# Sixteen x transposes in one go, six pairs of split weights, and raw buffers in the dead residual rows

## The chip, the cores and the metric

One core of one Trainium2 chip runs the whole layer. The metric is device microseconds of one execution. The kernel before took 2453.9 us, the median of three runs (2450.39 to 2454.22). The engines are TensorE (PE in the rows; PEld is its weight load), VectorE (DVE), ScalarE (ACT), GpSimd (POOL) and SyncE (SP), which issues DMAs.

## The reference

One decoder layer in float32 on 1024 tokens of 1024 channels: RMS norm, an attention and pooling mix with a residual add, RMS norm, then a mixture of experts, and a last RMS norm. The change concerns the mixture of experts:

```python
logits = hf @ w_router + b_router                       # 32 experts, top 4 of each token
gates = softmax(top_vals)
gu = xb @ w_gate_up[e] + b_gate_up[e]                   # xb: the tokens of one expert, 1024 -> 2048
gate, up = minimum(gu[:, :D], 7.0), clip(gu[:, D:], -7.0, 7.0)
act = gate * sigmoid(1.702 * gate) * (up + 1.0)
y = act @ w_down[e] + b_down[e]                         # 1024 -> 1024
out = segment_sum(y * gate_of_token, token)             # back to the token rows
```

## The kernel before

The layer is five functions, one after the other: project, attend, project_out, route, experts, and then combine. project_out leaves the residual rows in x2 (eight tiles of 128 tokens, 32 KB a partition) and the normed rows in DRAM (h_rows). route makes the gates and a table of blocks: a block is up to 160 tokens of one expert, and here there are 32 of them, so one for each expert. It also loads the first six weight chunks.

experts runs a loop over the blocks on all five engines at once; semaphores alone order them. A block has 12 weight chunks of 1 MB. Chunks 0 to 7 are gate and up in turn (256 output columns each, GU = 8), chunks 8 to 11 are quarters of w_down. A product of two float32 matrices is made from high and low parts: weights w are split into w_hi (ScalarE, a rounding copy, line 1198) and w_lo (VectorE, w minus w_hi, line 1285), the tokens into x_s (high and low), the activations into a_s.

- SyncE loads chunk n into raw[n % 6] once w_lo of chunk n-6 is made (lines 1081 to 1098).
- ScalarE and VectorE run through steps c = 1 to 12 of a block. In step c they split chunk c+3 (AHEAD = SPLIT - 1; SPLIT = 4 pairs of buffers), which must wait until TensorE has finished chunk c-1. Behind it come the block's own operations, in the order of the code: halves (ScalarE reads half of the product and adds the bias, line 1218), sums (VectorE adds the other half and clamps, lines 1327 to 1332), the sigmoid (line 1251), swiglu, a_high, a_low.
- TensorE runs chunk 0 to 7 (function chunk, lines 1428 and 1430) and then down for chunks 8 to 11 (lines 1443 to 1455). Chunk c waits for the sums of chunk c-2, whose bank it writes. If a block has more than 128 tokens (wide), the products are 160 columns wide, and each down chunk has twelve more matmuls for the 32 extra rows; otherwise (narrow) 128 columns and none.
- The token rows of the next block are gathered from h_rows by GpSimd (gather, line 1123: one indirect DMA for 128 rows, one for 32), transposed by TensorE (line 1412) into two banks xt, and split by x_high and x_low (lines 1203 and 1308). The sixteen transposes stand in two groups: twelve (channel groups 0 and 1) after the first down chunk, four (group 2) after the second. Group 2 reuses the bank of group 0 and so waits for x_low of group 0 (line 1407).
- The row indices come from a small product, token_list, after chunk 2, and the reductions in indices, in VectorE's step 4. GpSimd gathers after product 1 of the block.
- At the end of a block ScalarE scales the result into y_ext and y_main (y_take, lines 1227 and 1229), and GpSimd adds them to acc_rows in DRAM with two indirect DMAs (scatter, line 1136). Chunk 1 of the next block writes the bank that y_ext is read from, so it waits for that read (line 1424). In ScalarE's last step the order is: split, halves of chunk 0 of the next block, y_take of the second half.
- At the start of experts the down bias goes into x2 (line 1344), and GpSimd stores x2 as the first value of acc_rows (lines 1154 and 1157). From then on x2 is not used until combine.

Of the kernel before, what the change touches and what calls it, by code (L numbers as in the profile page):

```python
# [16 lines left out]
F32 = mybir.dt.float32  # L17
# [35 lines left out]
SPLIT = 4  # L53
# [7 lines left out]
def hybrid_moe_kernel(nc, x, g_mix, w_in, pool_w, pool_scale, w_out, g_moe, w_router, b_router,  # L61
# [6 lines left out]
    with ExitStack() as keep:  # L68
# [765 lines left out]
def route(nc, k, w_gate_up, w_down, b_gate_up, b_down, raw, raw_in):  # L834


    with ExitStack() as c:
# [177 lines left out]
def experts(nc, k, w_gate_up, w_down, h_rows, acc_rows, raw, raw_in):  # L1015

    with ExitStack() as c:
# [9 lines left out]
        gate = [sb(f"gate{i}", [P, MC, SLOTS]) for i in range(2)]  # L1027
        sig = [sb(f"sig{i}", [P, MC, SLOTS]) for i in range(2)]
        up = [sb(f"up{i}", [P, MC, SLOTS]) for i in range(2)]
        glu = [sb(f"glu{i}", [P, MC, SLOTS]) for i in range(2)]  # L1030
        y_main, y_ext = sb("y_main", [P, D]), sb("y_ext", [EXT, D])
# [10 lines left out]
        LIST = 480  # L1042
        lists = xt[1][:, LIST:LIST + 16].rearrange("p (s n) -> p s n", s=2)
        x2, gT = k["x2"], y_main[0:E_, :]
# [8 lines left out]
        b_gu_ok, gt_full, gt_ok, bias_full, x2_ok, acc_in = (  # L1053
            sem(n) for n in ("b_gu_ok", "gt_full", "gt_ok", "bias_full3", "x2_ok", "acc_in"))
# [12 lines left out]
        ACC_STORES = TT + 2  # L1067
# [7 lines left out]
        with nc.Block() as block:  # L1075

            @block.sync
            def _(sp):
# [22 lines left out]
            def _(pool):  # L1101
# [18 lines left out]
                def gather(turn):  # L1120
                    until(idx_ok, turn)
                    for s, n in enumerate(SEG):
                        nc.gpsimd.indirect_dma_start(  # L1123
                            out=rows[s][:], out_offset=None, in_=h_rows,
                            in_offset=bass.IndirectOffsetOnAxis(ap=idx_next[0:n, s:s + 1], axis=0)).then_inc(rows_in, 16)
# [19 lines left out]
                pool.sem_inc(y_free, 1)  # L1145
# [3 lines left out]
                gather(1)  # L1149
                columns(expert_of(1), 1)  # L1150
                take_list()
                for t in range(TT):
                    until(x2_ok, 2 * t + 2)
                    pool.dma_start(acc_rows[t * P:(t + 1) * P, :], x2[:, t, :]).then_inc(acc_in, 16)
                for a in range(T, ROWS, P):
                    n = min(P, ROWS - a)
                    pool.dma_start(acc_rows[a:a + n, :], x2[0:n, 0, :]).then_inc(acc_in, 16)
                until(acc_in, 16 * ACC_STORES)

                def product(b, j):  # L1160

                    until(sig_ok, PC * b + j + 1)
                    nc.gpsimd.tensor_tensor(sig[j % 2][:], gate[j % 2][:], sig[j % 2][:], ALU.mult).then_inc(pre_ok, 1)  # L1163

                def body(b, last):
                    for j in range(1, PC):
                        product(b, j)
                        if j == 1 and not last:
                            gather(b + 2)
# [7 lines left out]
                    if not last:  # L1177
                        product(b + 1, 0)
                    until(y_out, 32 * b + 32)
                    pool.sem_inc(y_free, 1)  # L1180
                    if not last:
                        take_list()

                product(0, 0)
# [5 lines left out]
            def _(act):  # L1190
# [9 lines left out]
                def x_high(turn, g):  # L1200
                    n, ko = XG[g], sum(XG[:g])
                    act.wait_ge(xt_full, XGS * turn + g + 1)
                    nc.scalar.activation(x_s[:, ko:ko + n, 0, :], xt[g % 2][:, 0:n * SLOTS].rearrange("p (k t) -> p k t", k=n),  # L1203
                                         ACT.Copy).then_inc(x_hi_ok, 1)

                def a_high(b, j):
                    act.wait_ge(glu_ok, PC * b + j + 1)
                    nc.scalar.activation(a_s[:, MC * j:MC * j + MC, 0, :], glu[j % 2][:], ACT.Copy).then_inc(a_hi_ok, 1)  # L1208
# [29 lines left out]
                for c_ in range(2, SPLIT):  # L1238
                    hi(0, c_, True)
                halves(0, 0)  # L1240

                def body(b, last):
                    for c_ in range(1, CHUNKS + 1):
# [5 lines left out]
                        if c_ < GU and c_ % 2 == 1:  # L1249
                            act.wait_ge(gate_ok, PC * b + j + 1)  # L1250
                            nc.scalar.activation(sig[j % 2][:], gate[j % 2][:], ACT.Sigmoid, scale=ALPHA).then_inc(sig_ok, 1)  # L1251
# [24 lines left out]
            def _(dve):  # L1276
# [28 lines left out]
                def x_low(turn, g):  # L1305
                    n, ko = XG[g], sum(XG[:g])
                    dve.wait_ge(x_hi_ok, XGS * turn + g + 1)
                    nc.vector.tensor_tensor(x_s[:, ko:ko + n, 1, :], xt[g % 2][:, 0:n * SLOTS].rearrange("p (k t) -> p k t", k=n),  # L1308
                                            x_s[:, ko:ko + n, 0, :].bitcast(F32), ALU.subtract).then_inc(x_lo_ok, 1)

                def swiglu(b, j):
                    dve.wait_ge(up_ok, PC * b + j + 1)
                    dve.wait_ge(pre_ok, PC * b + j + 1)
                    nc.vector.scalar_tensor_tensor(glu[j % 2][:], up[j % 2][:], 1.0, sig[j % 2][:], ALU.add,  # L1314
                                                   ALU.mult).then_inc(glu_ok, 1)

                def a_low(b, j):
                    dve.wait_ge(a_hi_ok, PC * b + j + 1)
                    nc.vector.tensor_tensor(a_s[:, MC * j:MC * j + MC, 1, :], glu[j % 2][:],
# [29 lines left out]
                for c_ in range(2, SPLIT):  # L1349
                    lo(0, c_, True)  # L1350
                sums(0, 0)

                def body(b, last):
                    for c_ in range(1, CHUNKS + 1):
# [16 lines left out]
                        if not last:  # L1371
                            if c_ == 4:
                                indices(b + 2)
                            if c_ == GU:
                                x_low(b + 1, 0)
                                x_low(b + 1, 1)
                            if c_ == GU + 1:
                                x_low(b + 1, 2)
# [8 lines left out]
            def _(pe):  # L1387
# [15 lines left out]
                def x_transposes(turn, groups):  # L1403
                    if groups[0] == 0:
                        pe.wait_ge(rows_in, 32 * turn + 32)
                    else:
                        pe.wait_ge(x_lo_ok, XGS * turn + 1)
                    for s, rows_n in enumerate(SEG):
                        for g in groups:
                            n, ko = XG[g], sum(XG[:g])  # L1410
                            for i in range(n):
                                ins = nc.tensor.transpose(xt[g % 2][:, i * SLOTS + s * P:i * SLOTS + s * P + rows_n],  # L1412
                                                          rows[s][:, (ko + i) * P:(ko + i + 1) * P],
                                                          k["ident"][0:rows_n, 0:rows_n])
# [56 lines left out]
                x_transposes(0, (0, 1))  # L1471
                x_transposes(0, (2,))
# [4 lines left out]
                def block_products(b, last, width):  # L1477
                    ext = width > P
                    for c_ in range(1, GU):
                        chunk(b, c_, width)  # L1480
                        if c_ == 2 and not last:
# [6 lines left out]
                    if not last:  # L1488
                        x_transposes(b + 1, (2,))
# [89 lines left out]
```

## Time and profile before

| | us |
|---|---|
| median of three runs | 2453.9 |
| the profiled execution | 2451.07 |
| its span | 2449.4 |
| TensorE busy | 2239.6 (91%) |
| VectorE busy | 1714.4 (70%) |
| ScalarE busy | 1403.9 (57%) |
| GpSimd busy | 576.3 (24%) |

The span is the time from the first to the last instruction of the profiled execution. Busy time counts executing instructions only. Matmuls overlap at their ends, so that a row of them has a start-to-start time that is shorter than the duration shown. "idle before" names what an engine waited for last.

### The profile page before, as it was taken

What the parts mean: (1) busy time and instruction counts of PE and PEld (TensorE: products, weight loads), DVE (VectorE), ACT (ScalarE), POOL (GpSimd) and SP (SyncE); (2) the same over time, 40 slices, a digit from 0 to 9 for tenths busy, and PEclk for the clock granted to TensorE, in tenths of its full rate; (3) what the DMA queues carried; (4) which work ended last, traced back from release to release, by engine and by line L of the source; (5) the groups of instructions that cost most, each with busy time, mean ns of one, the idle gap of its engine ahead of it and who ended that gap; (6) DMA issues with size and microseconds to landing.
All of it is one profiled execution on the core that took longest, in us unless ns stands there. A gap on an engine that the chain in (4) does not pass through costs nothing. (4 is left out here: it accounts for less than half of the span.)

```text
span 2449.4 us, 41754 instructions
## 1 busy us (share of the span) xinstructions
PE 2239.6 (91%) x14022; PEld 1915.6 (78%) x14023; DVE 1714.4 (70%) x2055; ACT 1403.9 (57%) x1840; POOL 576.3 (24%) x599
## 2 busy tenths in 40 slices
PE   7979999889699999999999999999999999999993
PEld 5758777678388888887888888888888888888882
DVE  4236866843576788787777787788787787777882
ACT  5133533421156777666766676677676676666762
POOL 0021211100122233322222333323233322232330
PEclk9977678689599999999999999999999999999997
DMA  4010000040677899788887797988787987777874
GB/s 133 9 35 18 17 0 0 10 164 35 215 240 232 257 287 285 240 257 244 274 248 233 236 285 235 283 273 274 246 276 234 284 279 244 233 239 233 275 218 157
DMA packets 371790, 486.15 MB, mean 198 GB/s; under 512 B 12193, under 2 KB 287137, under 8 KB 371713
## 3 DMA queue, kind: packets, MB, share of 16 engines
q1 hardware_dynamic: 358112, 438.75, 56.0%
q0 software_dynamic: 13632, 46.80, 7.6%
q8 instruction: 28, 0.46, 0.1%
q14 instruction: 18, 0.14, 0.0%
HBM read 450.65 MB, written 34.87 MB: 198 GB/s over the span
## 5 line engine op out<-in xcount | busy, mean ns | idle before, releaser
L1285 DVE TENSOR_TENSOR w_lo<-raw,w_hi 128x2048 fp32r<-128x2048 f32 x384 | 896.4, 2335 | 310.8 <-ACT w_hi L1198 303.5
L1428 PE MATMUL mm<-x_s,w_hi 128*128 128x320 f32 (+1 forms) x4096 | 1020.3, 342 | 34.6 <-ACT y_ext L1227 32.4
L1430 PE MATMUL mm<-x_s,w_lo 128*128 128x160 f32 (+1 forms) x4096 | 940.6, 230 | 0.0
L1198 ACT ACTIVATE w_hi<-raw 128x2048 fp32r<-128x2048 f32 x384 | 733.2, 1910 | 144.9 <-PE mm L1455 84.4
L1428 PEld LDWEIGHTS mm<-x_s,w_hi 128*128 128x128 f32 x4096 | 771.4, 188 | 44.1 <-ACT y_ext L1227 38.3
L1430 PEld LDWEIGHTS mm<-x_s,w_lo 128*128 128x128 f32 x4096 | 783.8, 191 | 1.2
L1218 ACT ACTIVATE half<-mm,b_gu 128x160 f32<-128x160 f32 x512 | 188.6, 388 | 166.2 <-PE mm L1430 164.9
L1136 POOL DMA_INDIRECT acc_rows<-y_main,idx_cur x32 | 52.2, 1632 | 778.9 <-ACT y_main L1229 778.9
L1163 POOL TENSOR_TENSOR sig<-gate,sig 128x320 f32<-128x320 f32 x128 | 197.6, 1550 | 130.1 <-ACT sig L1251 130.1
L1443 PE MATMUL dn<-w_hi,a_s 128*128 128x512 f32 x512 | 217.2, 424 | 0.0
L1444 PE MATMUL dn<-w_hi,a_s 128*128 128x512 f32 x512 | 209.0, 408 | 0.0
L1445 PE MATMUL dn<-w_lo,a_s 128*128 128x512 f32 x512 | 206.5, 403 | 0.0
L1123 POOL DMA_INDIRECT rows<-h_rows,idx_next x64 | 141.8, 2215 | 187.1 <-DVE idx_next L1303 165.5
L1208 ACT ACTIVATE a_s<-glu 128x320 fp32r<-128x320 f32 x128 | 60.2, 470 | 124.2 <-DVE glu L1314 124.2
L1445 PEld LDWEIGHTS dn<-w_lo,a_s 128*128 128x128 f32 x512 | 101.3, 198 | 24.0
L1443 PEld LDWEIGHTS dn<-w_hi,a_s 128*128 128x128 f32 x512 | 100.3, 196 | 23.5
L1412 PEld LDWEIGHTS xt<-ident,rows 32*128 32x128 f32 (+1 forms) x512 | 50.8, 142 | 85.3 <-DVE x_s L1308 48.2
L1444 PEld LDWEIGHTS dn<-w_hi,a_s 128*128 128x128 f32 x512 | 100.5, 196 | 18.8
L1412 PE MATMUL xt<-ident,rows 32*128 32x32 f32 (+1 forms) x512 | 65.3, 258 | 52.2 <-DVE x_s L1308 40.8
L436 ACT ACTIVATE wT<-tp 128x512 fp32r<-128x512 f32 (+3 forms) x96 | 43.9, 489 | 117.9 <-PE tp L605 117.9
L1203 ACT ACTIVATE x_s<-xt 128x480 fp32r<-128x480 f32 (+1 forms) x96 | 46.7, 521 | 109.3 <-PE xt L1412 109.3
L538 DVE TENSOR_TENSOR_SCAN stay<-stay 128x128 f32<-128x128 f32 (+7 forms) x64 | 89.1, 1392 | 24.7 <-POOL stay L478 24.5
(229 smaller groups left out, 3177.8 us busy)
## 6 DMA issues: line engine op xcount, KB each, us to landing
raw<-in_w_gate_up SPq DMA_DIRECT2D x256, 1024.0 KB, 5.4
raw<-in_w_down SPq DMA_DIRECT2D x128, 1024.0 KB, 5.5
h_rows<-H SPq DMA_DIRECT2D x9, 512.0 KB, 2.6
acc_rows<-x POOLq DMA_DIRECT2D x9, 512.0 KB, 2.9
X<-in_x SPq DMA_DIRECT2D x8, 512.0 KB, 6.6
w_qk<-in_w_in SPq DMA_DIRECT2D x8, 512.0 KB, 4.7
w_raw<-in_w_out SPq DMA_DIRECT2D x8, 512.0 KB, 4.8
x<-in_x SPq DMA_DIRECT2D x8, 512.0 KB, 9.5
```

The costliest lines, as they stand in the source:

```text
L538: nc.vector.tensor_tensor_scan(chain, chain, chain, 1.0, ALU.mult, ALU.bypass).then_inc(scan_ok, 1)
L1123: nc.gpsimd.indirect_dma_start(out=rows[s][:], out_offset=None, in_=h_rows, in_offset=bass.IndirectOffsetOnAxis(ap=idx_next[0:n, s:s + 1], ...
L1163: nc.gpsimd.tensor_tensor(sig[j % 2][:], gate[j % 2][:], sig[j % 2][:], ALU.mult).then_inc(pre_ok, 1)
L1198: nc.scalar.activation(w_hi[c_ % SPLIT][:], raw[c_ % RAW][:], ACT.Copy).then_inc(hi_done, 1)
L1218: nc.scalar.activation(half[c_ % 2][:, m, :], mm[:, MC * (c_ % 2) + m, SLOTS:2 * SLOTS], ACT.Identity, bias=b_gu[:, col:col + 1]).then_inc ...
L1285: nc.vector.tensor_tensor(w_lo[c_ % SPLIT][:], raw[c_ % RAW][:], w_hi[c_ % SPLIT][:].bitcast(F32), ALU.subtract).then_inc(lo_done, 1)
L1412: ins = nc.tensor.transpose(xt[g % 2][:, i * SLOTS + s * P:i * SLOTS + s * P + rows_n], rows[s][:, (ko + i) * P:(ko + i + 1) * P], k["iden ...
L1428: nc.tensor.matmul(dst[:, :, 0:width], hi_[:, ko, m * P:(m + 1) * P], x_s[:, ko, :, 0:width], start=ko == 0, stop=False)
L1430: ins = nc.tensor.matmul(dst[:, 0, 0:width], lo_[:, ko, m * P:(m + 1) * P], x_s[:, ko, 0, 0:width], start=False, stop=ko == KO - 1)
L1443: nc.tensor.matmul(dn[n][:], high, hi_[:, ko % 4, :], start=ko == 0, stop=False)
L1444: nc.tensor.matmul(dn[n][:], low, hi_[:, ko % 4, :], start=False, stop=False)
L1445: ins = nc.tensor.matmul(dn[n][:], high, lo_[:, ko % 4, :], start=False, stop=ko == KO - 1)
```

## The change

Four things are changed in experts, and one in route.

- SPLIT is 6 and AHEAD therefore 5. The space comes from x2: of the six raw buffers only three are their own, the others are x2's tiles 0 to 5; y_main and y_ext are x2's tiles 6 and 7; gate, sig, up and glu are parts of one tile, which also holds the transposed gates (gT) at the start.
- As x2 must first be stored, route loads only raw 0 to 2; SyncE loads raw 3 to 5 in experts after the ten stores have landed. ScalarE and VectorE split chunks 0 to 3 before the first sums (FIRST_SPLIT), and 4 and 5 behind.
- The sixteen x transposes stand together after the first down chunk. Group 2 has columns 320 to 479 of the first two mm banks in place of xt[0]. x_high and x_low of all groups follow in step 8.
- On ScalarE y_take of the second half comes before halves of the next block's chunk 0.
- The token list comes after chunk 1, the indices in step 3; the gather of 128 rows after product 1, that of 32 after product 2. Product 0 of a block is in its own turn of GpSimd's loop, with the wait for the scatter of the block before and the copy of the list behind it.

```diff
-SPLIT = 4
+OWN_RAW = 3
+SPLIT = 6
+FIRST_SPLIT = 4
...
-            raw = [moe.enter_context(nc.sbuf_tensor(f"raw{i}", [P, KO, CC], F32)) for i in range(RAW)]
+            raw = [part(f"raw{i}", [P, KO, CC])[:] for i in range(OWN_RAW)]
+            for i in range(RAW - OWN_RAW):
+                raw.append(k["x2"][:, 2 * i:2 * i + 2, :].rearrange("p t d -> p (t d)").rearrange("p (k n) -> p k n", k=KO))
...
-                for c_ in range(RAW):
+                for c_ in range(OWN_RAW):
                     sp.dma_start(raw[c_][:], chunk_source(w_gate_up, w_down, c_, 0)).then_inc(raw_in[c_], 16)
...
+        x_cols = [xt[0][:, 0:3 * SLOTS].rearrange("p (k t) -> p k t", k=3),
+                  xt[1][:, 0:3 * SLOTS].rearrange("p (k t) -> p k t", k=3),
+                  mm[:, 0:2, 2 * SLOTS:3 * SLOTS]]
...
+                sp.wait_ge(y_out, OUT_AHEAD)
+                e = expert_of(0)
+                for c_ in range(OWN_RAW, RAW):
+                    sp.dma_start(raw_of(c_), chunk_source(w_gate_up, w_down, c_, e)).then_inc(raw_in[c_], 16)
...
                 def body(b, last):
-                    for j in range(1, PC):
+                    for j in range(PC):
                         product(b, j)
-                        if j == 1 and not last:
-                            gather(b + 2)
+                        if j == 0:
+                            until(y_out, OUT_AHEAD + 32 * b)
+                            pool.sem_inc(y_free, 1)
+                            take_list()
+                        elif j <= len(SEG) and not last:
+                            gather(b + 2, j - 1)
+                        if j == len(SEG) and not last:
                             columns(expert_of(b + 2), b + 2)
...
-                for c_ in range(2, SPLIT):
+                for c_ in range(2, FIRST_SPLIT):
                     hi(0, c_, True)
                 halves(0, 0)
+                for c_ in range(FIRST_SPLIT, SPLIT):
+                    hi(0, c_, True)
...
                             if c_ == GU:
-                                x_high(b + 1, 0)
-                                x_high(b + 1, 1)
-                            if c_ == GU + 1:
-                                x_high(b + 1, 2)
+                                for g in range(XGS):
+                                    x_high(b + 1, g)
...
                         if c_ == CHUNKS:
+                            y_take(b, 1)
                             if not last:
                                 halves(b + 1, 0)
-                            y_take(b, 1)
...
-                            if c_ == 4:
+                            if c_ == 3:
                                 indices(b + 2)
...
-                def x_transposes(turn, groups):
-                    if groups[0] == 0:
-                        pe.wait_ge(rows_in, 32 * turn + 32)
-                    else:
-                        pe.wait_ge(x_lo_ok, XGS * turn + 1)
+                def x_transposes(turn):
+                    pe.wait_ge(rows_in, 32 * turn + 32)
+                    pe.wait_ge(sum_ok, GU * turn + SUM_AHEAD - 1)
...
-                        if c_ == 2 and not last:
+                        if c_ == 1 and not last:
                             token_list(b + 2)
                     early, late = range(4, 6), range(6, 8)
                     down(b, GU, range(4), ext)
                     if not last:
-                        x_transposes(b + 1, (0, 1))
+                        x_transposes(b + 1)
                     down(b, GU + 1, range(4), ext)
-                    if not last:
-                        x_transposes(b + 1, (2,))
```

## Rows read from the trace of the kernel before

**Rows 1.** The page: busy us, share of the span, instructions.
```profile
PE 2239.6 (91%) x14022; PEld 1915.6 (78%) x14023; DVE 1714.4 (70%) x2055; ACT 1403.9 (57%) x1840; POOL 576.3 (24%) x599
```
**Rows 2.** Waits of TensorE: engine, tile, line, awaited: us, times, longest.
```profile
PE xt L1412 <- DVE x_s L1308: 40.8, 18, 2.7
PE mm L1428 <- ACT y_ext L1227: 32.4, 31, 1.0
PE xt L1412 <- DMA rows<-h_rows,idx_next: 11.3, 17, 1.0
PE mm L1428 <- DVE w_lo L1285: 1.1, 1, 1.1
```
**Rows 3.** Timeline of TensorE: start, us, engine, line, what [idle before].
```profile
883.68 1.36 PE L1412 MATMUL xt<-ident,rows 128*128 128x128 f32 x12 [0.21 <-DMA rows<-h_rows,idx_next]
890.39 0.68 PE L1412 MATMUL xt<-ident,rows 128*128 128x128 f32 x4 [2.37 <-DVE x_s L1308]
903.50 0.38 PE L1428 MATMUL mm<-x_s,w_hi 128*128 128x256 f32 x1 [1.04 <-ACT y_ext L1227]
...
934.35 1.36 PE L1412 MATMUL xt<-ident,rows 128*128 128x128 f32 x12 [1.05 <-DMA rows<-h_rows,idx_next]
```
**Rows 4.** The same, down matmuls of two narrow blocks and what follows them.
```profile
842.74 0.50 PE L1443 MATMUL dn<-w_hi,a_s 128*128 128x512 f32 x1
...
848.39 0.30 PE L1428 MATMUL mm<-x_s,w_hi 128*128 128x320 f32 x1
...
891.00 0.51 PE L1443 MATMUL dn<-w_hi,a_s 128*128 128x512 f32 x1
...
893.35 0.63 PE L1444 MATMUL dn<-w_hi,a_s 128*128 128x512 f32 x1
...
898.22 0.30 PE L1428 MATMUL mm<-x_s,w_hi 128*128 128x320 f32 x1
```
**Rows 5.** Stretches: us, busy of each engine, granted clock, DMA share, GB/s.
```profile
891.00:898.30 7.30, 7.30 (x27) 5.82 (x26) 4.75 (x3) 3.50 (x3) 0.00 (x0) 0.77 0.97 304
...
831.70:880.50 48.80, 44.65 (x339) 41.26 (x338) 40.93 (x44) 36.54 (x45) 16.13 (x15) 1.00 0.93 289
880.50:930.30 49.80, 46.17 (x338) 42.32 (x337) 40.57 (x43) 36.55 (x45) 14.53 (x14) 0.97 0.88 275
1222.00:1281.00 59.00, 57.95 (x386) 49.04 (x385) 44.36 (x46) 37.06 (x46) 15.31 (x13) 1.00 0.81 248
...
1070.00:1080.00 10.00, 10.00 (x92) 9.95 (x91) 9.87 (x11) 6.85 (x10) 3.25 (x3) 1.00 1.04 344
```
**Rows 6.** Timeline of ScalarE at the end of a narrow block.
```profile
1058.14 1.89 ACT L1198 ACTIVATE w_hi<-raw 128x2048 fp32r<-128x2048 f32 x1
1059.94 0.37 ACT L1218 ACTIVATE half<-mm,b_gu 128x160 f32<-128x160 f32 x1
...
1060.93 0.66 ACT L1227 ACTIVATE y_ext<-mm,gate_cur 32x512 f32<-32x512 f32 x1
```
**Rows 7.** Timeline of VectorE: steps 1 and 3, and step 11.
```profile
1015.22 2.29 DVE L1285 TENSOR_TENSOR w_lo<-raw,w_hi 128x2048 fp32r<-128x2048 f32 x1 [3.60 <-ACT w_hi L1198]
...
1024.94 1.17 DVE L1319 TENSOR_TENSOR a_s<-glu,a_s 128x320 fp32r<-128x320 f32 x1
...
1057.22 2.29 DVE L1285 TENSOR_TENSOR w_lo<-raw,w_hi 128x2048 fp32r<-128x2048 f32 x1 [3.15 <-ACT w_hi L1198]
```
**Rows 8.** GpSimd's second gather; landings of gathers (1030:1042), of raw loads (830:1230).
```profile
1034.02 2.93 POOL L1123 DMA_INDIRECT rows<-h_rows,idx_next  x1 [0.30 <-issue]
...
DMA to landing us min/median/max: 7.5/7.7/7.8
...
DMA to landing us min/median/max: 4.9/5.4/7.6
```
**Rows 9.** The start: landings of the last two stores (line 1157); TensorE's chunk 3.
```profile
DMA to landing us min/median/max: 4.7/4.8/4.8
...
694.32 0.42 PE L1428 MATMUL mm<-x_s,w_hi 128*128 128x320 f32 x1
```

More of the change, by code:

```diff
@@ L1026, in experts @@
         half = [sb(f"half{i}", [P, MC, SLOTS]) for i in range(2)]
[L1027 to L1031, printed above, removed]
+        pieces = sb("pieces", [P, 8, MC * SLOTS])
+        gate, sig, up, glu = ([pieces[:, 2 * n + i, :].rearrange("p (m s) -> p m s", m=MC) for i in range(2)] for n in range(4))
+        x2 = k["x2"]
+        gT = pieces[0:E_].rearrange("p n s -> p (n s)")[:, 0:T]
+        y_main, y_ext = x2[:, TT - 2, :], x2[0:EXT, TT - 1, :]
         neg_slot = sb("neg_slot", [P, SLOTS], BF16)
@@ L1052, in experts @@
         xt_full, x_hi_ok, x_lo_ok = sem("xt_full"), sem("x_hi_ok"), sem("x_lo_ok")
-        b_gu_ok, gt_full, gt_ok, bias_full, x2_ok, acc_in = (
-            sem(n) for n in ("b_gu_ok", "gt_full", "gt_ok", "bias_full3", "x2_ok", "acc_in"))
+        b_gu_ok, gt_full, gt_ok, bias_full, x2_ok = (
+            sem(n) for n in ("b_gu_ok", "gt_full", "gt_ok", "bias_full3", "x2_ok"))
         ext_read, y_ok, y_out, y_free = (sem(n) for n in ("ext_read", "y_ok", "y_out", "y_free"))
@@ L1066, in experts @@
         EXT_AHEAD = 2
-        ACC_STORES = TT + 2
+        OUT_AHEAD = 16 * (TT + 2)
         def last_block(eng):
@@ L1118, in columns, with gather @@
                                             ALU.add).then_inc(rank_ok, 1)
-                def gather(turn):
+                def gather(turn, s):
                     until(idx_ok, turn)
[L1122 to L1125, printed above, removed]
+                    nc.gpsimd.indirect_dma_start(
+                        out=rows[s][:], out_offset=None, in_=h_rows,
+                        in_offset=bass.IndirectOffsetOnAxis(ap=idx_next[0:SEG[s], s:s + 1], axis=0)).then_inc(rows_in, 16)
                 def bias_gu(e):
@@ L1176, in body @@
                         scatter(buf, s)
-                    if not last:
[L1178 to L1184, printed above, removed]
+                    if last:
+                        until(y_out, OUT_AHEAD + 32 * b + 32)
                 with pool.Fori(0, final) as b:
@@ L1202, in x_high @@
                     act.wait_ge(xt_full, XGS * turn + g + 1)
-                    nc.scalar.activation(x_s[:, ko:ko + n, 0, :], xt[g % 2][:, 0:n * SLOTS].rearrange("p (k t) -> p k t", k=n),
+                    nc.scalar.activation(x_s[:, ko:ko + n, 0, :], x_cols[g],
                                          ACT.Copy).then_inc(x_hi_ok, 1)
@@ L1250, in body @@
                             act.wait_ge(gate_ok, PC * b + j + 1)
-                            nc.scalar.activation(sig[j % 2][:], gate[j % 2][:], ACT.Sigmoid, scale=ALPHA).then_inc(sig_ok, 1)
+                            nc.scalar.activation(sig[j % 2], gate[j % 2], ACT.Sigmoid, scale=ALPHA).then_inc(sig_ok, 1)
                             if j:
@@ L1348, in _ @@
                 one_hot(2)
-                for c_ in range(2, SPLIT):
+                for c_ in range(2, FIRST_SPLIT):
                     lo(0, c_, True)
                 sums(0, 0)
+                for c_ in range(FIRST_SPLIT, SPLIT):
+                    lo(0, c_, True)
                 def body(b, last):
@@ L1371, in body @@
                         if not last:
-                            if c_ == 4:
+                            if c_ == 3:
                                 indices(b + 2)
                             if c_ == GU:
[L1375 to L1378, printed above, removed]
+                                for g in range(XGS):
+                                    x_low(b + 1, g)
                             if c_ == GU + 3:
@@ L1401, in token_list @@
                     ins.then_inc(list_full, 1)
-                def x_transposes(turn, groups):
-                    if groups[0] == 0:
-                        pe.wait_ge(rows_in, 32 * turn + 32)
-                    else:
-                        pe.wait_ge(x_lo_ok, XGS * turn + 1)
+                def x_transposes(turn):
+                    pe.wait_ge(rows_in, 32 * turn + 32)
+                    pe.wait_ge(sum_ok, GU * turn + SUM_AHEAD - 1)
                     for s, rows_n in enumerate(SEG):
-                        for g in groups:
-                            n, ko = XG[g], sum(XG[:g])
+                        for g, n in enumerate(XG):
                             for i in range(n):
-                                ins = nc.tensor.transpose(xt[g % 2][:, i * SLOTS + s * P:i * SLOTS + s * P + rows_n],
-                                                          rows[s][:, (ko + i) * P:(ko + i + 1) * P],
-                                                          k["ident"][0:rows_n, 0:rows_n])
+                                ko = sum(XG[:g]) + i
+                                ins = nc.tensor.transpose(x_cols[g][:, i, s * P:s * P + rows_n],
+                                                          rows[s][:, ko * P:(ko + 1) * P], k["ident"][0:rows_n, 0:rows_n])
                             if s == 1:
```

26 lines of the change are left out of this document (11 added, 15 removed).

## The prediction

> **What bounds the kernel now.** I read the busy shares of the page first [rows 1]: TensorE is busy for 91% of the span, the others for 70% at most. The expert part (about 680 to 2410 us, 32 blocks) is TensorE's: only what it executes or waits for there counts. Its waits [rows 2] name what can be won: 40.8 us before the last four x transposes, in 18 places, for VectorE's x_s; 32.4 us ahead of chunk 1 of each of 31 blocks, for ScalarE's y_ext; 11.3 us before the first twelve transposes, in 17 places, for the gathered rows. Weights (w_lo) are waited for once, 1.1 us. The timeline [rows 3] shows where they lie. In a narrow block (up to 128 tokens, 17 of them) the rows come 0.21 to 1.05 us late, and the last four transposes stand idle for 2.37 us, because VectorE still reads the bank that they write. In a wide block the down chunks carry twelve more matmuls each and cover both; of its 59.0 us TensorE is busy for 57.95 [rows 5].
>
> There is a fourth loss, which no wait shows. After the idle time at 890.39 a 512-column matmul takes 0.63 us, and the 24 from 891.00 to 898.22 take 7.22; in the same place of the block before, the 24 from 842.74 to 848.39 take 5.65 [rows 4]. That is 1.57 us lost. The granted clock is 0.77 over 891.0:898.3, and 1.00 over the whole block before [rows 5]: TensorE fell from 2.4 to 1.2 GHz for a part of it, after its idle time. Of the 17 such stretches 11 are slow (like 891.00, 7.2 us) and 6 are fast (like 842.74); no wide block has one.
>
> **The change part by part.**
> *All sixteen transposes after the first down chunk.* Group 2 gets columns in the first two mm banks and waits only for the sum of gate-up chunk 6, long made. The wait for x_s goes: 17 of the 18 lie in the loop, 40.8 less the 1.3 of block 0 is 39.5 us (that 1.3 falls into the new stall at the start). Next in line is x_low of all three groups, which chunk 0 of the next block needs. The transposes would end 0.7 us later than the twelve do; three x_high and three x_low, none longer than y_ext's 0.66 us [rows 6], run in step behind one w_hi and w_lo and end some 5 us on, while 36 down matmuls keep TensorE for 36 x 0.235 = 8.5 us. Nothing is late: -39.5. If they were, the bound is what stands today, 0.
> *The clock.* With that idle time gone I take all 11 drops to go: 11 x 1.57 = -17.3. The bounds are that and, with a drop in all 17 places, +9.4. I stand at the first end because 1.05 us idle with 1.36 us of transposes, at 934.35, gave no drop [rows 3, 4], and what will be left is no longer: 1.36 + 0.68 us of transposes and up to 0.5 idle.
> *y_take before halves(b+1, 0) on ScalarE.* Today y_ext waits behind the half of chunk 0 that ends with that chunk [rows 6]. Put first, it needs only the last down chunk. ScalarE copies w_hi from 1058.14 and takes its next instruction at 1059.94; y_ext there would end at 1060.60, and TensorE, whose chunk 0 ends at 1060.6, could have gone on at 1060.4. So in a narrow block 0.2 us are left, in a wide one nothing: -32.4 + 17 x 0.2 = -29.0. Bounds: -32.4 and 0.
> *List one chunk earlier, gathers split.* The indices are made in VectorE's step 3 instead of 4, so the big gather starts some 3 us sooner; but the 32-row gather now stands behind product 2 on GpSimd, whose sigmoid ends at 1030.3. With the product it would be issued near 1032.9 instead of 1034.02; a gather lands 7.5 to 7.8 us after issue [rows 8], so by 1040.7, and TensorE, 1.04 us earlier than today, asks at 1040.1. Two thirds of the wait go: -8. Bounds: -11.3, and +9 (0.5 us more in 17 blocks). Product 2 no longer stands behind both gathers; that cost VectorE, not TensorE.
> *Six pairs.* w_hi(c+5) follows chunk c-1 as w_hi(c+3) did, and raw chunk n+6 is still needed six steps after it is asked for. TensorE gets two chunks more of slack on weights that it does not wait for [rows 2]; that one wait is the first turn of the loop, and stays. Worth 0; at best -1.1. Product 0, the list copy and the wait for the scatter keep their order on GpSimd, and y_free comes 45 us before y_take asks.
> *VectorE as the next limit.* The narrow block of 49.8 us [rows 5] would last 49.8 - 2.37 - 1.57 - 1.04 + 0.2 = 45.0. VectorE is busy for 40.57 us of it, and its waits of 3.60 us for ScalarE's table loads and w_hi [rows 7], and of 0.9 for the w_hi after, stay: 45.1. That is a tie, and inside the block sums c must be there before chunk c+2. Sums 1 ends 7.7 us after chunk 0 today and chunk 3 would start 8.0 after it; a slowed a_low (1.17 us, [rows 7]) can push sums 3 past the start of chunk 5 by 0.3. I take 0.3 x 17 = +5. Bounds: 0, and +31: of VectorE's 9.2 idle us in that block I let only the wait of 3.15 for the last down chunk [rows 7] shrink, so that its floor is 46.6 + 0.2, 1.8 us above the forecast.
> *The start.* Raw 3 to 5 lie in x2, free only when the accumulator stores have landed: the last is issued at 676.0 and takes up to 4.8 us [rows 9], so 680.8. A raw load takes at least 4.9 to 5.4 us [rows 8], so raw 3 lands near 686.1 and each next one 3.0 us later (1.05 MB at the 344 GB/s of a full stretch, [rows 5]): raw 6 at 695. ScalarE copies it (1.9), then loads the sigmoid's table (1.3), makes the sigmoid (0.5) and halves 1 (0.6); sums 1 is made at 700, and chunk 3 starts there instead of at 694.32 [rows 9]: 5.7 us. TensorE idles for some 3 and 5 us in it, which may cost one drop of the clock: +7. Bounds: +3 and +14. Raw 6 and 7, which SyncE asked for at 646 and 677, now stand behind these three in its queue; that is in the 695.
>
> **The sum.** 2451.1 (the profiled execution; 1.7 of it lie around its span of 2449.4) - 39.5 - 17.3 - 29.0 - 8 + 5 + 7 = 2369.3. The profiled time is 2.8 us under the median of the three runs and inside their range; I forecast 2370.
>
> **Rivals.**
> *A, VectorE becomes the bound.* For it: the tie above. Against: most of its idle time today is waiting for a TensorE that itself waits. At 26 us of its upper bound: 2396.
> *B, the clock still drops.* For it: sixteen transposes in a row are 2.04 us without a product, with a late row 2.5. Against: the six narrow blocks without a drop, and none after the twelve alone. A drop in all 17: 2370 + 17.3 + 9.4 = 2397. The Trainium skill, page "TensorE: Matmul & The Clock Gate", section Part 4: PE-mode transpose, has it that transposes don't count as a busy array as matmuls do; by it the new stretch is idle as a whole. The trace agrees in so far as drops follow the 2.37 + 0.68 us and not the shorter stretch.
> *C, the DMA engines.* They are busy for 0.93 x 48.8 = 45.4 us in one narrow block and 0.88 x 49.8 = 43.8 in the next [rows 5], against 45.0 to come. For it: in a row of narrow blocks no slack is left. Against: loads land after 4.9 to 7.6 us [rows 8], and have six steps. At 46.8 us a block: 2370 + 31 = 2401.
> *D, slower.* ScalarE takes each w_hi ahead of halves, in order. Should a raw load land later than six steps after its issue, halves, sums and TensorE stall, and six pairs don't help. The shortest six steps, around the down chunks, are some 16 us, so this decides once landings exceed 16 us. At 3 us a block it gives 2370 + 31 x 3 = 2463, and it is slower than before from 2.7 us a block. Only the 0.93 speaks for it.
> *E, less goes than the waits say*: y_ext stands behind a late ScalarE (0.7 of 1.04 stays, 31 times) and the rows come as late as now: 2370 + 22 + 8 = 2400.
>
> **How the numbers follow.** Forecast 0.60 (own range 2354 to 2385), A 0.13, B 0.08, C 0.06, E 0.06, D 0.03, and 0.04 for all losses small (2350). The range of 2350 to 2404 holds most of all but D; as the places of the rivals are uncertain too, I call that 0.8. A measurement of this kernel can tell 0.2%, 5 us, from no change: faster 0.95, same 0.01, slower 0.04.
>
> **What would show it.** In TensorE's waits x_s and y_ext under 5 us each and rows under 6; the down stretch of narrow blocks at clock 1.00; these blocks 45 to 45.5 us long, wide ones 58; chunk 3 of block 0 near 700. New waits of TensorE for gate or up sums above 15 us would show A; 0.63 us matmuls after the transposes B; a wait of w_hi for the raw DMA C or D. The forecast is wrong if narrow blocks stay above 47 us.

## The result

The changed kernel takes 2342.2 us (median of 4 runs, 2340.1 to 2346.7) against 2452.1 for the kernel before beside it; the ratio of the runs is 0.9555, 95% interval 0.9536 to 0.9574. The forecast was 2370 with a range down to 2350: the way was right and the gain is larger, 110 us instead of 84, and the time lies below the range.

The page of the changed kernel, busy us and share of the span, answers [rows 1]:

```profile
span 2341.8 us, 41760 instructions
PE 2207.5 (94%) x14022; PEld 1907.5 (81%) x14023; DVE 1719.5 (73%) x2055; ACT 1394.1 (60%) x1840; POOL 692.8 (30%) x599
```

TensorE is busy for 32 us less than before, though it executes the same 14022 matmuls; the other 75 us are idle time that went. Its waits in the experts part (awaited: us, times, longest), against [rows 2] (y_ext now lies in x2 and shows as x; gate, up, sig and glu as pieces):

```profile
PE mm L1434 <- DVE pieces L1336: 8.8, 3, 7.5
PE mm L1434 <- issue: 1.8, 1, 1.8
PE mm L1434 <- DVE w_lo L1294: 0.7, 1, 0.7
PE mm L1434 <- ACT x L1236: 0.2, 1, 0.2
```

The three large waits are gone, not reduced: 40.8 for x_s, 11.3 for rows to nothing, and 32.4 for y_ext to 0.2. What is new is 8.8 us for sums, nearly all of it one wait in the first block. Stretches of the changed kernel (columns as in [rows 5]): a narrow block, a wide one, and the loop whole.

```profile
886.50:930.50 44.00, 43.93 (x338) 41.28 (x336) 41.30 (x44) 36.13 (x45) 20.50 (x14) 1.00 0.97 308
1222.00:1279.00 57.00, 57.00 (x383) 48.66 (x382) 41.93 (x44) 36.83 (x45) 18.99 (x14) 1.00 0.78 245
708.00:2322.00 1614.00, 1594.23 (x11308) 1422.15 (x11307) 1316.63 (x1354) 1143.64 (x1419) 619.94 (x408) 1.00 0.86 268
```

TensorE is busy for 43.93 of 44.00 us of the narrow block, at clock 1.00; VectorE for 41.30 (94%) and the DMA engines for 97% of it. All three are close to full there, but TensorE sets the end.

The timeline of TensorE's transposes, in two narrow blocks and two wide ones:

```profile
886.54 0.82 PE L1419 MATMUL xt<-ident,rows 128*128 128x128 f32 x6
...
930.50 0.82 PE L1419 MATMUL xt<-ident,rows 128*128 128x128 f32 x6
...
1227.56 0.82 PE L1419 MATMUL xt<-ident,rows 128*128 128x128 f32 x6
1228.22 0.38 PE L1419 MATMUL mm<-ident,rows 128*128 128x128 f32 x2
1228.53 0.56 PE L1419 MATMUL xt<-ident,rows 32*128 32x32 f32 x6
1228.92 0.28 PE L1419 MATMUL mm<-ident,rows 32*128 32x32 f32 x2
1229.14 0.50 PE L1449 MATMUL dn<-w_hi,a_s 128*128 128x512 f32 x1
...
1284.99 0.82 PE L1419 MATMUL xt<-ident,rows 128*128 128x128 f32 x6
```

This narrow block lasts 930.50 - 886.54 = 43.96 us (others that a narrow one follows up to 44.6), a wide one 57.43. In the kernel before, a wide block lasted 59.07, as these transposes of it show:

```profile
1256.42 1.30 PE L1412 MATMUL xt<-ident,rows 128*128 128x128 f32 x12
1257.66 0.50 PE L1443 MATMUL dn<-w_hi,a_s 128*128 128x512 f32 x1
...
1263.33 0.62 PE L1412 MATMUL xt<-ident,rows 128*128 128x128 f32 x4
1263.88 0.50 PE L1443 MATMUL dn<-w_hi,a_s 128*128 128x512 f32 x1
...
1315.49 1.30 PE L1412 MATMUL xt<-ident,rows 128*128 128x128 f32 x12
```

So 1.64 us went from a wide block, whose only wait was 1.04 us. The 0.60 us beyond that wait is, over 31 blocks, the largest thing the prediction lacked. The whole account, by start times: from the first down matmul of block 0 to that of block 31 it was 1671.7 us (714.94 to 2386.69) and is 1557.3 (725.79 to 2283.08), 114.5 less; the first block, from its first product, is 11.5 longer; the end is 3.9 and the part ahead 0.6 shorter. Together 107.5, the difference of the spans.

### The profile page after: what moved, and what is told of

Its sections match the earlier page's. It is cut to its first block and busy times, and to the rows that moved or that the text cites. A ratio compares the mean times of both kernels' runs of the same rounds, so it can differ in the third digit from the quotient of the medians.

```text
span 2341.8 us, 41760 instructions
## 1 busy us (share of the span) xinstructions
PE 2207.5 (94%) x14022; PEld 1907.5 (81%) x14023; DVE 1719.5 (73%) x2055; ACT 1394.1 (60%) x1840; POOL 692.8 (30%) x599
## 5 line engine op out<-in xcount | busy, mean ns | idle before, releaser
L1434 PE MATMUL mm<-x_s,w_hi 128*128 128x320 f32 (+1 forms) x4096 | 1023.7, 343 | 13.6 <-DVE pieces L1336 8.8
L1434 PEld LDWEIGHTS mm<-x_s,w_hi 128*128 128x128 f32 x4096 | 772.6, 189 | 24.3 <-DVE pieces L1336 11.3
L1294 DVE TENSOR_TENSOR w_lo<-raw,w_hi 128x2048 fp32r<-128x2048 f32 x192 | 439.6, 2289 | 120.6 <-ACT w_hi L1207 109.0
L1294 DVE TENSOR_TENSOR w_lo<-x,w_hi 128x2048 fp32r<-128x2048 f32 x192 | 439.1, 2294 | 119.9 <-ACT w_hi L1207 112.7
L1207 ACT ACTIVATE w_hi<-x 128x2048 fp32r<-128x2048 f32 x192 | 365.9, 1916 | 136.6 <-PE mm L1461 126.8
L1207 ACT ACTIVATE w_hi<-raw 128x2048 fp32r<-128x2048 f32 x192 | 367.2, 1913 | 7.9 <-PEq L871 7.5
L1172 POOL TENSOR_TENSOR pieces<-pieces 128x320 f32<-128x320 f32 x128 | 286.1, 2235 | 182.7 <-ACT pieces L1262 182.7
L1146 POOL DMA_INDIRECT acc_rows<-x,idx_cur x64 | 109.9, 1718 | 657.0 <-ACT x L1238 647.3
L1328 DVE TENSOR_TENSOR a_s<-pieces,a_s 128x320 fp32r<-128x320 f32 x128 | 121.5, 949 | 17.7 <-ACT a_s L1217 17.7
L1336 DVE TENSOR_TENSOR pieces<-mm,half 128x320 f32<-128x320 f32 x256 | 123.5, 482 | 4.6 <-ACT half L1227 4.6
L1133 POOL DMA_INDIRECT rows<-h_rows,idx_next x64 | 104.7, 1636 | 73.1 <-DVE idx_next L1312 64.4
L1217 ACT ACTIVATE a_s<-pieces 128x320 fp32r<-128x320 f32 x128 | 60.1, 469 | 98.9 <-DVE pieces L1323 98.9
```

Of the source, the lines that this page charges most:

```text
L1146: nc.gpsimd.indirect_dma_start(out=acc_rows, out_offset=bass.IndirectOffsetOnAxis(ap=idx_cur[0:SEG[s], s:s + 1], axis=0), in_=buf[:], in_o ...
L1172: nc.gpsimd.tensor_tensor(sig[j % 2], gate[j % 2], sig[j % 2], ALU.mult).then_inc(pre_ok, 1)
L1207: nc.scalar.activation(w_hi[c_ % SPLIT][:], raw[c_ % RAW][:], ACT.Copy).then_inc(hi_done, 1)
L1294: nc.vector.tensor_tensor(w_lo[c_ % SPLIT][:], raw[c_ % RAW][:], w_hi[c_ % SPLIT][:].bitcast(F32), ALU.subtract).then_inc(lo_done, 1)
L1336: nc.vector.tensor_tensor(dst[:], mm[:, q:q + MC, 0:SLOTS], half[c_ % 2][:], ALU.add).then_inc(sum_ok, 1)
L1434: nc.tensor.matmul(dst[:, :, 0:width], hi_[:, ko, m * P:(m + 1) * P], x_s[:, ko, :, 0:width], start=ko == 0, stop=False)
```

## The experiments

Loop times below are from the first down matmul of block 0 to that of block 31, start times of the profiled executions. The lists of waits leave out the small ones.

**One part alone: transposes in one go** (one_go), in the kernel before. The calls are shown; x_high, x_low and the place of group 2 follow them as in the change:

```diff
-                x_transposes(0, (0, 1))
-                x_transposes(0, (2,))
+                x_transposes(0)
...
-                        x_transposes(b + 1, (0, 1))
+                        x_transposes(b + 1)
                     down(b, GU + 1, range(4), ext)
-                    if not last:
-                        x_transposes(b + 1, (2,))
```

> The kernel before with one part of the change: all sixteen x transposes after the first down chunk, group 2 in the mm banks (four pairs, own raw buffers, y_take behind halves, list and gathers as before). Theory (the end is TensorE's own stream; a wait costs its idle time and a restart of some 0.2 to 0.3 us that no wait row shows; the clock falls only after the idle time of 2.4 us): 39.5 for x_s, 17.3 for 11 drops of the clock, about 0.35 x 31 = 11 for one switch to transposes instead of two, so near 2383; the waits for rows (11) and y_ext (32) stay. Rival (idle time alone counts, the clock stays as it was): 2411. Rival (the gain needs six pairs): well above 2400.

Measured: 2389.4 us (ratio 0.9754, 0.9735 to 0.9774), loop 62.7 us shorter. Its waits in the experts part, as above:

```profile
PE mm L1424 <- ACT y_ext L1230: 32.4, 31, 1.0
PE xt L1409 <- DMA rows<-h_rows,idx_next: 12.0, 15, 1.2
PE xt L1409 <- DVE up L1328: 2.6, 2, 1.3
```

and the stretch of its loop (columns as in [rows 5]):

```profile
716.00:2347.00 1631.00, 1581.56 (x11169) 1400.42 (x11168) 1311.26 (x1337) 1139.95 (x1398) 513.97 (x400) 1.00 0.83 262
```

No x_s wait, and not one drop of the clock, though rows (0.6 to 1.3 us) and y_ext are waited for as before. A wide block lasts 58.74 us, 0.33 less without any wait of its own having gone: one switch to transposes and back instead of two. The rows above show it in place: from the first transpose to the down matmul behind its group it is 1.24 and 0.55 us in the kernel before and 1.58 in one group (1227.56 to 1229.14), and the first matmul behind a group takes 0.33 us to the next start instead of 0.23. 39.5 + 17.3 + 31 x 0.33 = 67; new waits take 4.3 of it (3.3 for rows, among them the two that the list puts down to up, and 1.0 for w_lo, in five places). That leaves the 62.7. Idle time alone (2411) is refuted, and so is that the gain needs six pairs.

**The other part alone: y_take first** (ytake_first), in the kernel before:

```diff
                         if c_ == CHUNKS:
+                            y_take(b, 1)
                             if not last:
                                 halves(b + 1, 0)
-                            y_take(b, 1)
```

> The kernel before with y_take of the second half ahead of halves of the next chunk 0, nothing else. Theory with the restart: 32.4 of idle time and 31 x 0.2 for restarts go, near 2412, a wide block shrinks from 59.06 to about 57.8 us, and the 11 drops of the clock stay, as x_s is still waited for. Idle time alone: 2418 to 2419 and a wide block of 58.02.

Measured: 2415.3 us (0.9858, 0.983 to 0.9886), loop 34.8 us shorter. Its waits in the experts part:

```profile
PE xt L1412 <- DVE x_s L1308: 35.9, 18, 2.7
PE xt L1412 <- DMA rows<-h_rows,idx_next: 16.8, 17, 1.5
```

One of its down stretches behind an x_s wait, columns as in [rows 5], the granted clock being the third from the end:

```profile
1984.50:1991.80 7.30, 7.30 (x29) 5.92 (x28) 4.16 (x3) 3.62 (x3) 0.00 (x0) 0.77 0.98 315
```

The transposes of two wide blocks in its timeline:

```profile
1243.11 1.30 PE L1412 MATMUL xt<-ident,rows 128*128 128x128 f32 x12
...
1300.90 1.30 PE L1412 MATMUL xt<-ident,rows 128*128 128x128 f32 x12
```

The y_ext wait is gone from the list. The wide block lasts 57.79 us, 1.28 less, where the wait removed is 1.04: the restart of the matmuls behind a wait costs 0.24 us that the wait's row doesn't hold. With the 0.33 of the transposes that makes the 1.6 of the changed kernel. This holds for wide blocks. In the 17 stretches behind narrow blocks, with their waits for rows and x_s, the loop got 16.6 us shorter where the waits in the rows shrank by 17.2: nothing beyond the rows came back there, and why was not separated. Rows come 0.3 us later relative to a TensorE that asks sooner.

The drops of the clock are still there, in 10 places. Seven stand behind an x_s wait, one of these twice as long as the others; three stand behind a wait for rows of 1.3 to 1.5 us and the twelve transposes, as here:

```profile
883.94 1.36 PE L1412 MATMUL xt<-ident,rows 128*128 128x128 f32 x12 [1.49 <-DMA rows<-h_rows,idx_next]
...
886.03 0.62 PE L1443 MATMUL dn<-w_hi,a_s 128*128 128x512 f32 x1
```

**Undoing the same step in the changed kernel** (ytake_late): halves(b + 1, 0) ahead of y_take(b, 1) again.

> The changed kernel with y_take put back behind halves of chunk 0. Theory: 31 waits of 1.04 us and 31 restarts of 0.2 come back, 2342 + 38 = 2380, and the clock does not fall after 1.04 us. Rival (a shorter block lets ScalarE reach y_ext later still, or the clock falls again): over 2390.

Measured: 2377.5 us (0.97, 0.9684 to 0.9717), loop 30.2 us longer than the changed kernel's, with "PE mm L1434 <- ACT x L1236" back at 32.4 us in 31 waits and no clock drop in the loop. A wide block is 58.71 us, 1.28 more. Narrow ones grow by less (45.1 against 44.0 to 44.6), and the loop by 9.5 us less than 31 x 1.28 = 39.7. As I read it, VectorE's short delays, below, vanish behind the wait.

**Without the six pairs** (four_pairs_own_raw):

```diff
-OWN_RAW = 3
-SPLIT = 6
+OWN_RAW = 6
+SPLIT = 4
```

> The changed kernel with four pairs and all six raw buffers of their own, loaded in route: the whole change but the six pairs and what they need. Theory (six pairs are worth 0, the raw buffers in x2 cost 10.9 us in the first block): 2332, TensorE without waits in the loop. Rival (the 27 us by which the change beat the forecast come from the six pairs, since VectorE is busy for 94% of a narrow block and needs the slack): 2350 to 2370, with waits of TensorE for w_lo.

Measured: 2350.2 us (0.9589, 0.9573 to 0.9605): 8 us slower than the changed kernel, although its first block is 10.7 us shorter. The loop is 15.3 us longer. Its waits in the experts part:

```profile
PE dn L1449 <- DVE w_lo L1294: 10.1, 17, 0.7
PE mm L1434 <- DVE pieces L1336: 3.3, 9, 0.4
```

The timeline of step 8 in one narrow block, first VectorE, then TensorE:

```profile
880.96 2.29 DVE L1294 TENSOR_TENSOR w_lo<-raw,w_hi 128x2048 fp32r<-128x2048 f32 x1 [1.40 <-ACT w_hi L1207]
...
883.31 0.50 PE L1449 MATMUL dn<-w_hi,a_s 128*128 128x512 f32 x1 [0.59 <-DVE w_lo L1294]
```

Each of the 17 narrow blocks waits for w_lo of chunk 11. That w_lo is made in step 8, and its w_hi comes late, after the last a_high of the block; the w_lo ends at 883.25 and TensorE stood ready at 882.7. In the kernel before, TensorE arrived there more than 3 us later, for it had waited for rows and x_s, and so no row showed this wait. The theory that six pairs are worth nothing (2332) is refuted: they are worth 15 us of the loop once the other waits are gone. They are not what beat the forecast, though, as their net gain is 8 us.

**What of the six pairs does it** (six_pairs_ahead3): six buffers, splits in the order of four (those ahead of the loop too).

```diff
-        AHEAD = SPLIT - 1
+        AHEAD = FIRST_SPLIT - 1
```

> The changed kernel with six pairs of buffers, but the order of the splits that four pairs had: step c splits chunk c+3, so that ScalarE and VectorE may do it as soon as chunk c-3 is done. Theory A (what six pairs buy is that the w_lo which a down chunk needs is made in step 6 instead of step 8): the order of four pairs brings back most of TensorE's waits for w_lo, since step 8 on VectorE is late for its own work and not for a free buffer: loop 10 us or more above the changed kernel, less some 4 us at the start, as only raw 4 is split ahead of sums 1. Theory B (free buffers are what counts): no waits for w_lo in the loop, 2336 to 2340.

Measured: 2342.8 us (0.9544, 0.9526 to 0.9562), the changed kernel's time, but put together otherwise: the first block 6.7 us shorter, the loop 7.1 longer, with this wait again, and a longer one in block 1, behind which the clock falls:

```profile
PE dn L1449 <- DVE w_lo L1294: 8.4, 17, 0.7
...
747.11 0.41 PE L1434 MATMUL mm<-x_s,w_hi 128*128 128x320 f32 x1 [1.71 <-DVE w_lo L1294]
```

So the wait itself follows the order (w_lo of chunk 11 in step 8 instead of step 6), as theory A had it, and free buffers don't remove it; but the 10 us or more in the loop that A asked for did not come. Of the 7.1 us, 2.6 lie between the first down matmuls of blocks 0 and 1 (61.0 us instead of 58.4), where four pairs lost only 0.1; the 17 stretches behind narrow blocks lost 4.6 against 15.5 with four pairs. So of the 15.3 us some 4.6 hang on the order and some 11 came with the two buffers; which of the small delays these remove was not separated.

**What the place of the raw buffers costs** (four_pairs_x2_raw): SPLIT = 4 only, raw 3 to 5 in x2.

> The changed kernel with four pairs and nothing else undone: raw 3 to 5 stay in x2. Against the run with four pairs and own raw buffers (2350) it shows what the place of the raw buffers costs by itself: theory, only the first block (5 to 10 us, 2355 to 2360), and 17 waits for w_lo again. Rival (landings into x2 are slower in the loop too): over 2365.

Measured: 2351.8 us (0.9586, 0.9566 to 0.9606). Against four pairs with own raw buffers the first block is 2.7 us longer and the loop 0.6: landing in x2 costs at most 0.6 us in the loop. The 5 to 10 us that I expected in the first block did not come. With four pairs the late raw buffers hurt less, I take it since ScalarE splits two chunks fewer ahead of the second sums; with one fewer (six_pairs_ahead3) the first block is 6.7 us shorter than in the changed kernel.

**Both gathers after product 1** (gathers_together), the list still early:

```diff
-                        elif j <= len(SEG) and not last:
-                            gather(b + 2, j - 1)
-                        if j == len(SEG) and not last:
+                        if j == 1 and not last:
+                            gather(b + 2, 0)
+                            gather(b + 2, 1)
```

> The changed kernel with both gathers after product 1, list and indices still one step earlier. If the earlier list removed the wait for rows, nothing comes back on TensorE for rows and the time stays at 2342 +- 3. If the split of the gathers did, 17 waits for rows return: 2350 or more. Product 2 then stands behind both gathers again, and its w_lo and swiglu delays may show in TensorE's waits.

Measured: 2345.2 us (0.9558, 0.9537 to 0.9579), no wait for rows, loop equal to 0.4 us. In its place TensorE has 16 waits for y_ext, 6.5 us together, which the loop time doesn't show as a loss. The split of the gathers is not what removed the rows wait.

**The list at its old place too** (list_as_before): on top of the last, token_list after chunk 2 and indices in step 4.

> The changed kernel with the token list, the indices and both gathers where they were (list after chunk 2, indices in step 4, both gathers after product 1). The run with both gathers after product 1 and the early list had no wait for rows. Theory (the early list is what removed that wait): rows would land some 31.3 us after chunk 0 and TensorE now asks at 29.8, so 17 waits of 1.5 us and their restarts come back, 2342 + 30 = 2372, and the clock may fall in some narrow blocks. Rival (the wait for rows went because the gathers land sooner in the new arrangement, whatever the list does): under 2350.

Measured: 2376.5 us (0.9688, 0.9666 to 0.971), loop 35.0 us longer than the changed kernel's. Its waits in the experts part:

```profile
PE xt L1419 <- DMA rows<-h_rows,idx_next: 18.1, 13, 2.3
PE xt L1419 <- DVE pieces L1336: 6.3, 4, 2.0
```

One of the four in the second line, in its timeline:

```profile
934.85 0.87 PE L1419 MATMUL xt<-ident,rows 128*128 128x128 f32 x6 [1.79 <-DVE pieces L1336]
```

These four are waits for rows too: the sum that the transposes need, that of chunk 6, ended at 929.05, while the gather of the last 32 rows landed at 934.73; that the sum of chunk 7 ended at 934.82 is what the list names. The early list removes the wait for rows, and in the changed kernel that is worth three times the 11.3 us of [rows 2]. The wait grows as TensorE comes sooner (24.4 us in 17 places), and the clock fell again in 6 of the 17 places, in two of them for twice the time, each time behind a wait for rows and the sixteen transposes. These waits were 1.2 to 2.35 us; two of 1.83 and 2.03 us had no drop.

**The first block** (early_raw, and early_raw2 beside changed_again): raw 3 to 5 loaded as the tiles under them are stored.

```diff
-                sp.wait_ge(y_out, OUT_AHEAD)
                 e = expert_of(0)
                 for c_ in range(OWN_RAW, RAW):
+                    sp.wait_ge(tile_out[c_ - OWN_RAW], 32)
...
-                    pool.dma_start(acc_rows[t * P:(t + 1) * P, :], x2[:, t, :]).then_inc(y_out, 16)
+                    pool.dma_start(acc_rows[t * P:(t + 1) * P, :], x2[:, t, :]).then_inc(tile_out[t // 2] if t // 2 < RAW - OWN_RAW else y_out, 16)
...
-                    pool.dma_start(acc_rows[a:a + n, :], x2[0:n, 0, :]).then_inc(y_out, 16)
+                    pool.dma_start(acc_rows[a:a + n, :], x2[0:n, TT - 1, :]).then_inc(y_out, 16)
```

> The changed kernel, with raw 3, 4 and 5 loaded each as soon as the two x2 tiles under it are stored (a semaphore for each pair of tiles; the two stores of the spare rows read tile 7 instead of tile 0). Theory (the first block lost 10.9 us because raw 3 to 5 waited for all ten stores): the first down matmul comes at 714 instead of 725.8, no stall of chunk 3 and no drop of the clock at 703, so 2331 to 2333; the loop as it was. Rival (the stall comes from the split of chunks 4 and 5 that ScalarE does ahead of step 1): 2338 to 2342.

In the changed kernel ScalarE stands for the loads of x2's buffers (686.26), splits raw 3, 4, 5 and 6 as they land 3 to 4.4 us apart, and only then comes to the halves that sums 1 needs:

```profile
686.26 1.92 ACT L1207 ACTIVATE w_hi<-x 128x2048 fp32r<-128x2048 f32 x1 [6.78 <-DMA x<-in_w_gate_up]
...
696.71 1.28 ACT L1207 ACT_TABLE_LOAD   x1 [1.15 <-DMA raw<-in_w_gate_up]
698.01 1.91 ACT L1207 ACTIVATE w_hi<-raw 128x2048 fp32r<-128x2048 f32 x1
...
701.60 0.66 ACT L1227 ACTIVATE half<-mm,b_gu 128x160 f32<-128x160 f32 x2
...
678.65 0.60 PE L1434 MATMUL mm<-x_s,w_hi 128*128 128x320 f32 x1 [1.83 <-issue]
702.84 0.63 PE L1434 MATMUL mm<-x_s,w_hi 128*128 128x320 f32 x1 [7.54 <-DVE pieces L1336]
725.79 0.43 PE L1449 MATMUL dn<-w_hi,a_s 128*128 128x512 f32 x1
```

With the early loads, the first product and the first down matmul of block 0 are:

```profile
683.02 0.60 PE L1437 MATMUL mm<-x_s,w_hi 128*128 128x320 f32 x1 [1.83 <-issue]
720.48 0.43 PE L1452 MATMUL dn<-w_hi,a_s 128*128 128x512 f32 x1
```

37.5 us instead of 47.1 (the kernel before: 35.6), and the loop is 1556.9, unchanged. Measured: 2336.2 us (0.9519, 0.9501 to 0.9536), 6 us less than the changed kernel where I expected 10. The profiled execution was longer ahead of the experts by 4 us. Both again, beside each other on one chip:

> The changed kernel itself once more, beside early_raw2 on the same chip, to compare the two in the same minutes: 2340 to 2344.

> The kernel of early_raw again. Its loop and the changed kernel's are equal to 0.4 us, and its first block is 9.7 us shorter, so it should be 9 to 10 us faster than changed_again; the first run showed 6, with the parts ahead of the experts 4 us longer in its profiled execution. If it is 5 to 7 again, part of the gain is lost elsewhere.

Measured: 2341.9 (0.9554, 0.9538 to 0.957) and 2332.1 us (0.9516, 0.9498 to 0.9534), 9.8 us apart. That is the fastest of all, 118 us under the kernel before.

## Why the prediction was wrong, step by step

- *Transposes in one go*: right in place and in the price of the wait (-39.5), shown by one_go.
- *The clock*: all 11 drops gone, -17.3, as taken; one_go has none, ytake_first keeps them. Rival B did not come, but its mechanism exists: list_as_before has drops with the sixteen transposes behind a late row, from a wait of 1.2 us on, while one_go had waits up to 1.34 us without a drop. So the margin of this term was thinner than the prediction took it to be.
- *The missing term, and the step that failed*: the sum priced a removed wait at its idle time. In wide blocks a restart costs 0.24 us more (ytake_first, ytake_late) and a switch to transposes and back 0.33 (one_go). In all, the loop gave back 114.5 us where waits and drops were 39.5 + 32.2 + 11.3 + 17.3 = 100.3. These 14.2 us, net of what VectorE took, were nowhere in the sum or its bounds. Had they not come, the time would be 2356 us, inside the range; they are the largest of the differences. If narrow blocks gave back what wide ones do, it would be 31 x 0.59 = 18.3 us before VectorE's part.
- *VectorE as the next limit* (+5): what is left of the loop's 114.5 after 39.5, 32.2, 11.3, 17.3 and 18.3 is 4 us of loss. That is a remainder, not a measurement. The 9.5 us by which ytake_late's loop grew less than its wide blocks say hint at more, and then narrow blocks gave back some 5 us more as well; the two readings are not told apart. The changed kernel shows the kind of this loss, pauses of a few tenths where chunk c+2 meets sums c, too short for the list of waits. Here sums 5 ends at 879.86 and chunk 7 starts at 879.91, where the pace of 0.24 us a pair gives 879.64:

```profile
879.38 0.48 DVE L1336 TENSOR_TENSOR pieces<-mm,half 128x320 f32<-128x320 f32 x1
...
879.40 0.34 PE L1434 MATMUL mm<-x_s,w_hi 128*128 128x256 f32 x1
879.58 0.22 PE L1436 MATMUL mm<-x_s,w_lo 128*128 128x128 f32 x1
879.91 0.39 PE L1434 MATMUL mm<-x_s,w_hi 128*128 128x256 f32 x1
```

  Its floor of 45.1 us was wrong all the same, as blocks of 43.96 show: the 3.60 us of waiting for ScalarE's table loads were slack, and a VectorE that comes later waits for them less, 0.38 us in this block:

```profile
909.42 2.29 DVE L1294 TENSOR_TENSOR w_lo<-raw,w_hi 128x2048 fp32r<-128x2048 f32 x1 [0.38 <-ACT w_hi L1207]
```

  Rival A fell with it.
- *Six pairs, worth 0*: wrong. The kernel before shows no wait that they could remove (six pairs alone were not run), but with the other steps done they save 15.3 us of the loop. That the sum came to no harm is luck: it let no w_lo wait appear, which only six pairs bring about. The step asked what TensorE waits for now, and not what it meets when it comes 3 us sooner.
- *y_take* (-29.0): -32.2. The 0.2 us that I left in each narrow block came once.
- *List and gathers* (-8): -11.3, and the reason is the list one step earlier, not the split.
- *The start* (+7): +11.5, inside its bounds. The mechanism was right, but for a step: raw 6 landed at 696.6 instead of 695, and ahead of its copy ScalarE loads a table for 1.28 us (696.71), which the prediction left out; it counted only the sigmoid's. So chunk 3 started at 702.84 instead of 700, and the drop of the clock that I allowed for came: its first matmul takes 0.63 us.
- *The end* (nothing): -3.9. From the last scatter's issue to the first load of combine it is 7.2 us instead of 10.9. The difference lies in one instruction of GpSimd behind the landing of the scatter, the DRAIN at the end of experts: 1.43 us instead of 5.54, which one_go and ytake_first still have. Why it is shorter in the kernels made from the changed one stays open.

The differences are -19.2 (restarts and switches with VectorE's part in them, -14.2 where the sum had +5), -3.2, -3.3, +4.5 and -4.6 (end and the part ahead): 26 us, which is what lies between the sum's -81.8 and the -107.5 measured. Rivals C and D: the DMA share rose to 0.97 in the narrow block and a raw load now takes longer, with the line below for 830 to 1230 us against the last line of [rows 8]. But ScalarE, which reads the raw buffers, waits for no load in the loop, so six steps are enough.

```profile
DMA to landing us min/median/max: 4.9/6.7/10.1
```

## What to carry to other kernels

Price a wait by the start times on both sides of it, in a stretch that has it and one that hasn't, not by the idle time in its row alone; on an engine that overlaps its instructions the difference adds up over a loop. Before a buffer or a look-ahead is called worthless because nobody waits for it, move the critical engine forward by what the other edits win and see which of its inputs is ready by then. When a dead tile gives its room to a buffer, release it piece by piece as its last readers finish: the one wait for all of them cost 9.7 of the 11.5 us that the first block lost.

## What the runs showed of the hardware

TensorE's row of a wait ends where the next matmul starts, but begins at the modelled end of the last, and consecutive rows overlap by 0.16 us (down matmuls of 0.39 us start 0.23 us apart); removing 1.04 us of idle time gave 1.28 in wide blocks, twice (ytake_first; the changed kernel against ytake_late). The Trainium skill, page "Perfetto Trace Analysis", section Tensor Engine Instruction (MATMUL, LD_WEIGHTS), says that a matmul's end in a profile is computed from its size and not observed; the trace agrees with that, as the idle time in the row falls short of what its removal gives back.

The granted clock fell after 2.37 us idle with 0.68 us of transposes [rows 3], in 11 of 17 such places, and not after 1.04 us idle before products, nor with sixteen transposes in a row and no wait. It also fell after 1.3 to 1.5 us idle with twelve transposes (ytake_first, 3 places) and after 1.2 to 2.35 us idle with sixteen (list_as_before, 6 of 17), but not after 1.83 and 2.03 us there, nor after 0.6 to 1.34 us with sixteen in one_go. So the length of the wait alone doesn't tell whether it falls, and what does is not shown here. In the loop a drop costs 1.57 us in place, so the 40.8 us wait for x_s was worth 17 us more than its row.
